# FFN down-projections of parts 0 and 1: seven block products in place of eight, on one Trainium2 core

### Which function is being tuned?

```python
def dwconv3(u, w, b):
    up = jnp.pad(u, ((0, 0), (1, 1), (0, 0)))
    return up[:, :-2] * w[0] + up[:, 1:-1] * w[1] + up[:, 2:] * w[2] + b

def conv_ffn(h, w_in, w_conv, b_conv, w_out):
    u = dwconv3(h @ w_in, w_conv, b_conv)
    gate, val = jnp.split(u, 2, axis=-1)
    return (jax.nn.silu(gate) * val) @ w_out
...
        sh1p, sc1p, g1p, sh2p, sc2p, g2p = ada_mod(c_ctx[None, :], w_ada[i], b_ada[i])
        sh1s, sc1s, g1s, sh2s, sc2s, g2s = ada_mod(c, w_ada[i], b_ada[i])
...
        xp = xp + g2p * conv_ffn(modulate(xp, sh2p, sc2p), w_ffn_in[i], w_ffn_conv[i],
                                 b_ffn_conv[i], w_ffn_out[i])
        xs = xs + g2s * conv_ffn(modulate(xs, sh2s, sc2s), w_ffn_in[i], w_ffn_conv[i],
                                 b_ffn_conv[i], w_ffn_out[i])
```

### What does the change do?

For parts 0 and 1 of every layer, the down-projection takes two output chunks (an `m`) against two hidden chunks and two token halves at a time, as 2x2 blocks, and forms seven products in place of eight (`PRODUCTS`), each against four pairs of hidden chunks.

- The seven products need sums and differences of token blocks (`t1` to `t4`), made while the pairs run by GpSimd (`token_sums`), by VectorE for a part's last pair, with ScalarE rounding them (`gated_blocks`), and of weight blocks (`y`, `x1`, `x2`), four sums of 128x512 for each `m`: the first `m` on GpSimd (`seven_weights`), the other three on VectorE (`weight_sums`).
- The products of an `m` lie in three PSUM banks of 322 columns. Some are added on top of an earlier one, which ScalarE first copies out for VectorE or VectorE first adds to `x`.
- The extra modulation units leave the down-projections. Some pairs take three units in place of two (`THIRD_UNITS`). `modulate` has one product buffer and writes its second product over the raw unit.
- Two `gated` buffers take turns. The loops over pairs and down-projection tiles of these parts are unrolled in the programs. Part 2 is as before.

```diff
-EXTRAS = {0: {0: 4, 1: 8}, 1: {1: 4}, 2: {1: 4}}
-
-
-WEIGHT_PLACES = {4: [0, 1, 2, 3, 6, 7, 10, 11, 12, 13], 8: [0, 1, 4, 5, 8, 9, 12, 13, 16, 17]}
-EXTRA_PLACES = {4: [4, 5, 8, 9], 8: [2, 3, 6, 7, 10, 11, 14, 15]}
-EXTRA_TURNS = {4: (0, 1, 1, 0, 1, 1, 0, 0), 8: (1, 1, 1, 1, 1, 1, 1, 1)}
+THIRD_UNITS = {0: {0: (2, 3, 4, 5, 6), 1: (0, 1, 2, 3, 4, 5, 6)}, 1: {1: (0, 2, 4, 6)}, 2: {1: (0, 2, 4, 6)}}
+
+
+SEVEN_PARTS = (0, 1)
+KPAIRS = 4
+MPAIRS = KC // 2
+PIECES_OF_PART = 2 * KPAIRS + 1
+PRODUCTS = {"p1": ("x0", 0, "b11", "a"), "p2": ("x0", 1, "b21", "c"), "p3": ("x2", 1, "b22", "b"),
+            "p4": ("y", 0, "t4", "a"), "p5": ("x1", 1, "t1", "b"), "p6": ("x2", 0, "t2", "a"),
+            "p7": ("x1", 0, "t3", "a")}
+ADDS_ONTO = ("p6", "p7", "p4", "p3")
+COMPLETED = [("p1", "p5", "p2", "p6", "p3", "p7", "p4"), ("p1", "p2", "p6", "p5", "p7", "p3", "p4")]
+ADDED = [("p1", "p5", "p6", "p2", "p7", "p3", "p4"), ("p1", "p2", "p6", "p5", "p7", "p3", "p4")]
+
+
...
-    return EXTRAS.get(layer, {}).get(part, 0)
+def ada_units(layer, part, pair):
+
+    return 2 + (pair in THIRD_UNITS[layer].get(part, ())) if ada_in_ffn(layer) else 0
+
+
+def ada_before(layer, part, pair):
+
+    return sum(ada_units(layer, part, i) for i in range(pair))
...
+            n.piece += PIECES_OF_PART
+
+        def banks_of(m):
+
+            places = ((sacc[0], 0), (sacc[0], 1), (sacc[1], 0)), ((sacc[1], 1), (acc[0], 0), (acc[0], 1))
+            return {name: t[:, b, 0:HALF] for name, (t, b) in zip("abc", places[m % 2])}
+
+        def weights_of(name, m):
+
+            return {"x0": (w_hi[0], w_lo[0]), "x1": x1, "x2": (w_hi[1], w_lo[1]), "y": y_block[m % 2]}[name]
+
+        def tokens_of(name, q):
+
+            tile, cols = {"b11": (b11, SPANS[0]), "b21": (b2, SPANS[0]), "b22": (b2, SPANS[1]), "t1": (t13, SPANS[0]),
+                          "t3": (t13, SPANS[1]), "t4": (t42, SPANS[0]), "t2": (t42, SPANS[1])}[name]
...
+            def weight_pair(u, split):
+
+                for z in range(2):
+                    cut((u + z) % SLOTS, split + z, w_hi[z][:], w_lo[z][:], UNIT)
+
+            def of_token_halves(out, first, second):
+
+                return nc.gpsimd.tensor_tensor(out, first, second, ALU.subtract).then_inc(t_done, 1)
+
+            def token_sums(pair, last):
+
+                q, even = pair // 2, pair % 2 == 0
+                k, piece = n.kpair + q, n.piece + 2 * q
+                g0, g1 = (g[:] for g in gates_of)
+                one, two_ = SPANS
+                if even:
+                    pool.wait_ge(g_ready, n.pair + pair + 1)
+                    of_token_halves(g0[:, one], g0[:, two_], g0[:, one])
+                    if last:
+                        pool.wait_ge(t_rounded, piece + 1)
+                        nc.gpsimd.tensor_tensor(t13[1][:, q, one], g0[:, one], t13[0][:, q, one].bitcast(f32), ALU.subtract
+                                                ).then_inc(t_ready, 1)
+                    return
+                pool.wait_ge(gated_done, n.pair + pair + 1)
+                pool.wait_ge(t_done, 4 * k + 1)
+                of_token_halves(g0[:, two_], g1[:, two_], g0[:, two_])
+                pool.wait_ge(g_ready, n.pair + pair + 1)
+                pool.wait_ge(t_done, 4 * k + 2)
+                of_token_halves(g1[:, two_], g1[:, two_], g0[:, one])
+                pool.wait_ge(t_done, 4 * k + 3)
+                of_token_halves(g1[:, one], g1[:, one], g1[:, two_])
+                for z, (t, g) in enumerate(((t13, g0), (t42, g1))):
+                    pool.wait_ge(t_rounded, piece + z + 1)
+                    nc.gpsimd.tensor_tensor(t[1][:, q, :], g, t[0][:, q, :].bitcast(f32), ALU.subtract).then_inc(t_ready, 1)
...
+            def seven_weights():
+
+                half = UNIT // 2
+                left, right = slice(0, half), slice(half, UNIT)
+                for m in range(MPAIRS):
+                    one, two_ = n.unit + 2 * m, n.unit + 2 * m + 1
+                    r1, r2 = raw[one % SLOTS], raw[two_ % SLOTS]
+                    split, of = n.split + 4 * m, n.mpair + m
+
+                    def lo_of(count, name, source):
+                        pool.wait_ge(weights_hi, split + count)
+                        hi, lo = weights_of(name, m)
+                        return nc.gpsimd.tensor_tensor(lo[:], source, hi[:].bitcast(f32), ALU.subtract)
+
+                    def summed_(out, first, second, op):
+                        return nc.gpsimd.tensor_tensor(out, first, second, op).then_inc(weight_sum, 1)
+
+                    lo_of(1, "y", r2[:, right]).then_inc(block_cut, 1)
+                    if m == 0:
+                        pool.wait_ge(block_cut, 2 * of + 1)
+                        summed_(r2[:, right], r2[:, left], r2[:, right], ALU.add)
+                        pool.wait_ge(raw_ready[one % SLOTS], 16 * (one // SLOTS + 1))
+                        pool.wait_ge(weight_sum, 4 * of + 1)
+                        summed_(r2[:, left], r1[:, left], r2[:, left], ALU.subtract)
+                    lo_of(2, "x0", r1[:]).then_inc(block_cut, 1)
+                    if m == 0:
+                        pool.wait_ge(block_cut, 2 * of + 2)
+                        pool.wait_ge(weight_sum, 4 * of + 2)
+                        summed_(r1[:, left], r2[:, right], r1[:, left], ALU.subtract)
+                        pool.wait_ge(weight_sum, 4 * of + 3)
+                        summed_(r1[:, right], r1[:, right], r1[:, left], ALU.subtract)
+                    lo_of(3, "x1", r2[:]).then_inc(unit_done[two_ % SLOTS], 1)
+                    lo_of(4, "x2", r1[:]).then_inc(unit_done[one % SLOTS], 1)
...
+            def seven_products(pairs):
+
+                u0 = n.unit
+                every = range(KPAIRS)
+                for m in range(MPAIRS):
+                    of, bank = n.mpair + m, banks_of(m)
+
+                    def part_of(name, tiles, ready=None):
+
+                        block_, side, source, where = PRODUCTS[name]
+                        for q in tiles:
+                            if ready is not None:
+                                pe.wait_ge(*ready(q))
+                            at_ = side * (UNIT // 2) + q * P
+                            done = product([bank[where]], [w[:, at_:at_ + P] for w in weights_of(block_, m)],
+                                           tokens_of(source, q), q == 0 and name not in ADDS_ONTO, q == KPAIRS - 1,
+                                           name in ADDS_ONTO)
+                        return done
+
+                    def whole(name, ready=None):
+                        part_of(name, every, ready).then_inc(product_ready, 1)
+
+                    if m == 0:
+                        early, late = range(KPAIRS - 1), [KPAIRS - 1]
+                        odd_ready = lambda q: (g_ready, pairs + 2 * q + 2)
+                        pe.wait_ge(result_taken, n.result - 1)
+                        pe.wait_ge(block_cut, 2 * of + 2)
+                        whole("p1", lambda q: (g_ready, pairs + 2 * q + 1))
+                        wait_unit(u0 + 1)
+                        whole("p5", lambda q: (t_ready, n.piece + 2 * q + 1))
+                        part_of("p2", early, odd_ready)
+                        wait_unit(u0)
+                        pe.wait_ge(state_copied, 2 * of + 1)
+                        part_of("p6", early, lambda q: (t_ready, n.piece + 2 * q + 2))
+                        pe.wait_ge(state_copied, 2 * of + 2)
+                        part_of("p3", early)
+                        part_of("p2", late, odd_ready).then_inc(product_ready, 1)
+                        part_of("p6", late, lambda q: (t_ready, n.piece + PIECES_OF_PART)).then_inc(product_ready, 1)
+                        part_of("p3", late).then_inc(product_ready, 1)
+                        pe.wait_ge(state_added, 7 * of + 3)
+                        whole("p7")
+                        pe.wait_ge(state_added, 7 * of + 5)
+                        whole("p4")
+                        continue
+                    if of > 1:
+                        pe.wait_ge(state_added, 7 * (of - 1))
+                    pe.wait_ge(block_cut, 2 * of + 2)
+                    whole("p1")
+                    whole("p2")
+                    wait_unit(u0 + 2 * m)
+                    pe.wait_ge(state_copied, 2 * of + 1)
+                    whole("p6")
+                    wait_unit(u0 + 2 * m + 1)
+                    whole("p5")
+                    pe.wait_ge(state_added, 7 * of + 3)
+                    whole("p7")
+                    pe.wait_ge(state_copied, 2 * of + 2)
+                    whole("p3")
+                    pe.wait_ge(state_added, 7 * of + 5)
+                    whole("p4")
 
...
+            def gated_blocks(gate, last):
+
+                q, odd = gate // 2, gate % 2
+                k, (g0, g1) = 4 * (n.kpair + gate // 2), (g[:] for g in gates_of)
+                one, two_ = SPANS
+
+                def rounded_(out, source, inc):
```

(149 more changed lines are left out.)

241 lines of the change are left out of this document (156 added, 85 removed).

### What does the profiler show before the change?

How to read it: one execution, slowest core, us unless ns; L and a number is a source line. 1 busy time by engine, 2 the same in 40 slices (tenths; PEclk the granted TensorE clock), 3 DMA queues, 4 the chain that set the end, 5 groups by cost and what they waited for, 6 DMA issues and landing times.

```text
span 2850.1 us, 45307 instructions
## 1 busy us (share of the span) xinstructions
PE 2609.5 (92%) x17139; PEld 2563.2 (90%) x17139; DVE 1606.4 (56%) x2717; ACT 918.6 (32%) x1369; POOL 837.1 (29%) x413
## 2 busy tenths in 40 slices
PE   7889999994699999997898889999999878999998
PEld 7879999994599999997887889999999878999997
DVE  5777667767764565664433345754657765313235
ACT  4133233232332332333322233422313434323232
POOL 0013333444233334412111113233343202333332
PEclk9889999997799999999988899999999999999999
DMA  7434344441143343422101012332434221222222
GB/s 265 175 108 155 115 151 150 146 162 36 45 148 110 127 138 128 164 68 67 45 31 38 30 37 75 126 133 103 147 119 147 90 74 60 74 74 74 74 74 75
DMA packets 84468, 296.22 MB, mean 104 GB/s; under 512 B 9792, under 2 KB 13440, under 8 KB 83968
## 3 DMA queue, kind: packets, MB, share of 16 engines
q1 hardware_dynamic: 77760, 283.15, 29.2%
q10 hardware_dynamic: 6592, 11.44, 1.2%
HBM read 291.62 MB, written 2.93 MB: 103 GB/s over the span
## 4 chain that ended last, share of the span: by engine, by line
PE 73%; DVE 9%; issue 9%; ACT 4%; POOL 3%; DMA 2%; ACTq 0%; DVEq 0%; SPq 0%; POOLq 0%
PE acc L633 68%; PE sacc L633 3%; POOL w_lo L498 2%; DMA raw<-in_stream 2%; PE sacc L855 1%; DVE x L1927 1%; DVE pt_lo L1845 1%; DVE rows L1803 1%; DVE rows L1796 1%; POOL res_ffn L498 1%; ACT w_hi L1185 0%; POOL w_next L498 0%; DVE first_products L2125 0%; DVE h_lo L1819 0%; DVE rows L1956 0%
## 5 line engine op out<-in xcount | busy, mean ns | idle before, releaser
L498 POOL TENSOR_TENSOR w_lo<-raw,w_hi 128x1024 fp32r<-128x1024 f32 (+3 forms) x317 | 718.6, 2272 | 1812.5 <-ACT w_hi L1185 1812.5
L633 PE MATMUL acc<-h_hi,w_hi 128*128 128x322 f32 x2880 | 908.2, 315 | 89.3 <-DVE x L1947 28.9
L633 PE MATMUL acc<-h_lo,w_hi 128*128 128x322 f32 x2880 | 902.9, 313 | 0.0
L633 PE MATMUL acc<-h_hi,w_lo 128*128 128x322 f32 x2880 | 901.6, 313 | 0.0
L633 PEld LDWEIGHTS acc<-h_hi,w_hi 128*128 128x128 f32 x2880 | 549.7, 191 | 99.6 <-issue 76.7
L633 PEld LDWEIGHTS acc<-h_lo,w_hi 128*128 128x128 f32 x2880 | 552.8, 192 | 0.2
L1185 ACT ACTIVATE w_hi<-raw 128x1024 fp32r<-128x1024 f32 (+2 forms) x283 | 293.0, 1036 | 797.4 <-PE acc L633 762.1
L633 PEld LDWEIGHTS acc<-h_hi,w_lo 128*128 128x128 f32 x2880 | 549.3, 191 | 0.0
L1969 DVE SCALAR_TENSOR_TENSOR products<-raw,cond 128x1024 f32<-128x1024 f32 x304 | 428.4, 1446 | 2.6 <-issue 2.5
L2024 DVE SCALAR_TENSOR_TENSOR conv<-acc,conv_w,conv 128x644 f32<-128x644 f32 x168 | 149.4, 889 | 377.1 <-ACT conv L1416 271.5
L633 PE MATMUL acc<-g_hi,w_hi 128*128 128x322 f32 x1120 | 350.0, 313 | 5.7 <-POOL w_lo L498 5.7
(11 more groups left out here) (250 smaller groups left out, 3673.9 us busy)
## 6 DMA issues: line engine op xcount, KB each, us to landing
raw<-in_stream SPq DMA_DIRECT2D x540, 512.0 KB, 3.3
x<-in_x ACTq DMA_DIRECT2D x1, 2576.0 KB, 14.1
cond<-in_cond ACTq DMA_DIRECT2D x2, 1024.0 KB, 6.1
inv_count<-in_inv_count ACTq DMA_DIRECT2D x1, 1328.0 KB, 5.8
out_y<-y ACTq DMA_DIRECT2D x2, 644.0 KB, 4.3
out_y<-y ACTq DMA_DIRECT2D x8, 161.0 KB, 2.6
rows<-in_rope ACTq DMA_DIRECT2D x1, 644.0 KB, 3.9
nyquist_raw<-in_nyquist ACTq DMA_DIRECT2D x1, 512.0 KB, 7.7
```

What stands on the lines that cost most here:

```text
L498: done = nc.gpsimd.tensor_tensor(lo[:, cols], raw[slot][:, cols], hi[:, cols].bitcast(f32), ALU.subtract)
L633: done = nc.tensor.matmul(o, lhs[lp], rhs[rp][half], start=first and z == 0, stop=last and z == 2)
```

### How long did it take before?

| what | value |
|---|---|
| median of 3 runs | 2847.94 us (2845.4 to 2851.46) |
| span of the profiled execution | 2850.1 us |
| mean granted TensorE clock, share of full speed | 0.951 |
| TensorE matmul, busy share of the span | 92% |
| TensorE weight load (runs beside the matmuls) | 90% |
| VectorE | 56% |
| ScalarE | 32% |
| GpSimd | 29% |
| chain of waits that ended last, share held by TensorE | 73% |

### Did it help?

Run time went up by 5.4%.

The changed kernel takes 3004.78 us (median of 4 runs, 2999.14 to 3013.52) against 2846.67 us, a ratio of 1.0541 (95% interval 1.0520 to 1.0562): 158 us slower, where 9 us faster was forecast, with a range that ended at 2868. The profiled execution spans 2997.3 us, 147 us more than the one before.

The account below looks back on a forecast made before the run. TensorE was taken as the limit where the change acts, with no idle time at full clock. Matmuls saved, stage starts and three-unit pairs gave -57 + 36 + 12 = -9 us: predicted 2838 us, range 2800 to 2868.

Parts of the forecast that it names:

- 57 us saved by 48 matmuls fewer in each of eight parts: Down-projections: 336 matmuls in place of 384, at 0.148 us each on TensorE, eight times, remove 57 us.
- A pair with three modulation units costs VectorE 14.0 us: Pairs: VectorE's 14.0 us against TensorE's 14.2; 1 us lost in each of layer 0's twelve such pairs, 12 us.
- The start of a stage, 36 us for GpSimd's row ahead of the second product: Stage starts: GpSimd's 12 to 13 us row before `x1` leaves TensorE idle 4 to 5.5 us, eight times, 36 us.
- no more than small waits: Inside a stage: a new `m` takes TensorE 12.3 us, GpSimd about 8 to 10, VectorE less; no term in the sum.
- The strongest way to the other side: Pairs: token sums delay weight cuts 0.5 us in most of 64 pairs, 30 us lost, about 2868 us; slower 0.28.

### Why was the prediction wrong?

A pair is here the gate and value tile of one hidden chunk, a stage one of the eight down-projections that were changed. The main cause of the 158 us: VectorE operations with two SBUF inputs and GpSimd operations do not run at the same time, and the change adds both kinds to pairs and stages in which TensorE had no slack. With VectorE's second input taken from PSUM where a bank was idle (values wrong, number and length of the operations as before), the changed kernel took 2875.7 us in place of 3004.8. That is 129 of the 215 us (158 slower, 57 of saved matmuls) by which it fell short. In the profiled executions, 119 us apart, 57 us came back in the pairs, 48 in the stages and 14 in the waits at their starts.

- **57 us saved by 48 matmuls fewer in each of eight parts: the count held, the time did not appear.** The stages have 336 matmuls, but take 60.4 to 64.3 us, where 50 was the length at the old spacing and 57.3 the length before.
- **A pair with three modulation units costs VectorE 14.0 us (its terms add up to 13.9), so it fits beside TensorE's 14.2: this step failed.** It counted VectorE alone. In two pairs of layer 0 VectorE has two-SBUF-input work of 12 x 1.22 (modulation products) + 2 x 0.83 (gate times value) + 0.50 + 0.84 (rests) = 17.6 us, and GpSimd 4 x 2.39 (weight rests) + 4 x 0.89 (token differences) + 2 x 1.55 (their rests) = 16.2 us, all lengths undisturbed; one after the other that is 16.9 us a pair against 14.2. The pairs of layer 0, part 1, took 16.7 us each. With two units, as before the change and without token sums, the same sum is 11.3 us and fits. The forecast gave layer 0 twelve us and "little elsewhere"; the pairs lost 38 in layer 0 and 26 in layers 1 and 2. With the modulation products reading PSUM, the part 1 pairs took 118.0, 114.0 and 114.0 us in place of 133.9, 122.4 and 122.3.
- **The warning was in the row used for the sum.** A modulation product was entered at its mean, 1.45 us. That mean is a mixture: before the change, 150 of 304 ran alone at 1.22 us and 154 beside GpSimd at 1.67 on average and 3.4 at most. Here a mean above the minimum for equal shapes was a wait written into a duration, and it grew with the other engine's load. Spare GpSimd work that nobody waited for, put into the unchanged kernel, raised the mean to 1.77 us and the time by 68 us.
- **The start of a stage, 36 us for GpSimd's row ahead of the second product: right in kind, begun too early.** The row was put at 12 to 13 us, from 8 us into the last pair. In layer 3, which has no modulation, it began at 8.2 us and took 11.8, and TensorE waited 0.4 us ahead of the first product and 3.2 ahead of the second. In layers 0 to 2 it began at 13.2 to 17.0 us and took 13.4 to 13.5, and TensorE waited 4.9 to 8.4 us ahead of the first product. In all it waited 39 us there and 22 more ahead of the second. The prediction had no term for the late beginning, 38 us over these six stages. For 8 of them GpSimd stood idle until ScalarE had rounded the row's first weight, and ScalarE had waited (12.0 us in all) for that weight's unit to land, which comes in one stream with the modulation units; the rest arose earlier in the pairs and was not taken apart. The row's extra length is turns with the last pair's modulation products. Neither was tried alone. With exclusion mostly removed the row itself still cost: cutting its four weight sums took the time from 2875.7 to 2834.4 us.
- **Inside a stage "no more than small waits", because GpSimd's 8 to 10 us and VectorE's lesser time fit into 12.3: the same error.** Without the wait before the second product, TensorE waits 5 us a stage (40.8 us in all) for VectorE's adds into `x`. VectorE's weight sums take 0.69 us alone and up to 2.77 beside GpSimd, a rest of the last pair's tokens 0.83 alone and up to 3.0. With PSUM inputs the waits on VectorE fell to 0.9 us a stage.
- **The clock was left out.** Before, these stages ran at a granted clock of 1.00 (2.4 GHz). After, TensorE had stood for 8.4 us ahead of one stage; the clock averaged 0.79 there and 0.92 over the stage, and from 534 to 536 us, at its beginning, it was 0.50, the 1.2 GHz level. Some 40 of the 336 matmuls stand over 0.2 us apart without a wait, 4.9 us more than at the old spacing. Over the eight stages such matmuls make 35 us and the waits 63, together 98 of the 102 us lost inside them. The waits thus cost more than their own length.
- **The strongest way to the other side was named as weight cuts delayed by 0.5 us in most of the 64 pairs, 30 us more and 2868 us.** For that wait alone the size came out, but not as described: in the pairs TensorE waited 32 us longer for weight rests than before, in 21 waits of up to 5.7 us. It is half of the 63 us that the pairs lost; 17 more are waits for VectorE's convolution. The reason given, the order of GpSimd's and ScalarE's work, was kept when the modulation products of part 1 read PSUM, and its pairs lost 4 us in layer 0 and nothing in layers 1 and 2.

What stays open: the runs that replace an operand leave some two-SBUF work in place (the first two pairs of part 0, the last pair, the gating products), so exclusion may cost more than these 129 us, and how the last 25 us over the kernel before divide between that rest, GpSimd's row and its late beginning is known only from one run. In layer 0 a pair with three units also passes five units through the four raw buffers. What that costs was not tried by itself; with the modulation products of part 1 on PSUM and the five units kept, the eight pairs together took 4 us more than before the change.

### What carries over to other kernels?

Where VectorE reads two SBUF tensors and GpSimd works on SBUF, add the two engines' undisturbed times in a stage and compare the sum with the stage's length; two busy shares that each fit say little. Look at the spread of durations among equal shapes: those that end a fixed time after the other engine's operation have waited, and one input in PSUM took an operation out of the contest here. A saving of one matmul in eight in a stage without gaps was spent here on waits at its start and inside it, and the lower clock that followed added to them.

### What did the runs show of the hardware?

That a whole GpSimd operation holds up a VectorE operation with two SBUF inputs, and the other way round, was not expected. A product of 1.22 us took up to 3.42 and, where it was held up, ended 1.08 us (median) after GpSimd's operation. In the other direction, after the change, GpSimd's 128x512 weight sum took 2.15 us in place of 1.27 beside this product:

```profile
1142.36 3.35 DVE L2264 SCALAR_TENSOR_TENSOR raw<-raw,cond 128x1024 f32<-128x1024 f32 x1
```

```profile
1141.29 3.33 POOL L643 TENSOR_TENSOR w_lo<-raw,w_hi 128x1024 fp32r<-128x1024 f32 x1
1144.70 2.15 POOL L646 TENSOR_TENSOR raw<-raw,raw 128x512 f32<-128x512 f32 x1
```

GpSimd's first operation ends at 1144.62, VectorE's at 1145.71 (1.09 later), and GpSimd's second at 1146.85 (1.14 after that): they take turns.

The Trainium skill states this on its page "SBUF — State Buffer", section "Who interferes with whom": a VectorE instruction with two SBUF inputs contends with a GpSimd instruction that reads SBUF. By the same page of the Trainium skill, section "Summary: rules for kernel authors", the one that comes second is blocked fully until the first finishes. The trace agrees by those ends, and by the products with a PSUM input, 1.21 to 1.22 us with GpSimd running or not.
